# The load of X moved to ScalarE's queue, shared load semaphores, and one VectorE step moved a head earlier

### Which function is being tuned?

```python
for layer in range(DEPTH):                      # DEPTH = 2
    h = _rmsnorm(h_res, ln1_g[layer])
    (c_q, c_kv, k_rope, sb_q, sb_k, sb_v,
     df_q, df_k, df_v, gate_logits) = _split_cols(h @ w_in[layer], IN_SIZES)
    out_a = _softmax_attention(q, k, v_mla, MLA_QK ** -0.5)         # 8 heads, from c_q, c_kv, k_rope
    out_b = _stick_breaking_attention(sb_q, sb_k, sb_v)             # 8 heads
    q1, q2 = (_rope(_rmsnorm(d, qn), pos) for d in halves(df_q))
    k1, k2 = (_rope(_rmsnorm(d, kn), pos) for d in halves(df_k))
    o_c = _differential_attention(q1, q2, k1, k2, df_v, lam)        # 4 heads
    out_c = _rmsnorm(o_c, diff_out_norm_g[layer]) * (1.0 - lam_init)
    gates = sigmoid(gate_logits + gate_b[layer])
    merged = (gates[:, :, 0] * (out_a @ wb_a.T) + gates[:, :, 1] * (out_b @ wb_b.T)
              + gates[:, :, 2] * (out_c @ wb_c.T))
    h_res = h_res + merged @ w_out[layer]
    h_res = h_res + square(relu(_rmsnorm(h_res, ln2_g[layer]) @ w_ff1[layer])) @ w_ff2[layer]

# within stick breaking, for one head:
z = scores(q, k)
log_keep = where(mask, log_sigmoid(-z), 0.0)
suffix = cumsum(log_keep, reverse=True) - log_keep
out = where(mask, exp(log_sigmoid(z) + suffix), 0.0) @ v
```

### What was edited?

There are two parts. At the start, the two loads of X (halves x_loads[0] and x_loads[1]) are issued by ScalarE, between the load of ident and ones and the load of COLS, and no longer by SyncE, whose first issues are now those of the ring's weights. The semaphores of the ones and of COLS become one, and TensorE, VectorE and ScalarE wait for both loads on it (a count of 32). In the stick-breaking stage, the third step of rope_dk (the rotation of the keys) comes ahead of the two gate steps, and the step counts of h = 6 and h = 7 go from 4 and 7 to 5 and 6: the rotation is now taken at h = 6. On TensorE and ScalarE that step is empty.

```diff
--- before.py
+++ after.py
@@ -255,8 +255,7 @@
     WD, WM = sb("wdense", [P, 4, WSLOT], F32), sb("wmoe", [P, 6, WSLOT], F32)
 
     x_loads = [nc.alloc_semaphore(f"x_loaded{j}") for j in range(2)]
-    ones_load, cols_load = nc.alloc_semaphore("ones_loaded"), nc.alloc_semaphore("cols_loaded")
-    table_loads, later_loads = nc.alloc_semaphore("table_loads"), nc.alloc_semaphore("later_loads")
+    first_loads, table_loads, later_loads = [nc.alloc_semaphore(n) for n in ("first_loads", "table_loads", "later_loads")]
     dense = Ring(WD, 4, [nc.alloc_semaphore(f"dense_landed{s}") for s in range(4)])
     gates_landed = [[[nc.alloc_semaphore(f"gates_landed{u}_{s}_{L}") for s in range(4)] for u in range(2)] for L in range(DEPTH)]
     downs_landed = [[nc.alloc_semaphore(f"downs_landed{s}_{L}") for s in range(2)] for L in range(DEPTH)]
@@ -338,7 +337,7 @@
         return GATES[c // 12][:, c % 12:c % 12 + n, :]
 
 
-    BESIDE_MLA, BESIDE_SB, BESIDE_DF = (2, 1, 1, 1, 1, 1, 1, 1, 1), (4, 4, 4, 4, 4, 5, 4, 7, 6), (2, 2, 2, 1, 1)
+    BESIDE_MLA, BESIDE_SB, BESIDE_DF = (2, 1, 1, 1, 1, 1, 1, 1, 1), (4, 4, 4, 4, 4, 5, 5, 6, 6), (2, 2, 2, 1, 1)
 
     def asked(L):
 
@@ -356,7 +355,7 @@
     def beside_sb(dq, dk, dv, rope_dq, rope_dk, gate, dqt, dkt):
         yield from in_turn((dq, 6), (dk, 6), (rope_dq, 1), (gate, 1), (dv, 1), (gate, 1), (rope_dq, 1), (dv, 1), (gate, 1),
                            (dv, 1), (rope_dq, 1), (gate, 1), (dv, 1), (rope_dk, 1), (gate, 1), (rope_dk, 1), (dv, 1), (gate, 1),
-                           (dv, 1), (gate, 2), (rope_dk, 1), (dqt, 4), (gate, 2), (dkt, 4))
+                           (dv, 1), (rope_dk, 1), (gate, 2), (dqt, 4), (gate, 2), (dkt, 4))
 
     def even_order(gla, moba, heads, mq, mk, mv, gv, gg):
 
@@ -1335,7 +1334,7 @@
 
             layer_norm(("ffn ln", L), ("yt", L), y_turned())
 
-        te.wait_ge(ones_load, 16)
+        te.wait_ge(first_loads, 32)
         for L in range(DEPTH):
             first_layer(L)
         te.wait_ge(later_loads, 64)
@@ -2248,8 +2247,7 @@
         VE.up(ve.memset(EPSC[:, 1:2], LN_EPS))
         VE.up(ve.memset(EPSC[:, 2:3], 1.0))
         VE.up(ve.memset(EPSC[:, 3:4], 0.0), "eps")
-        ve.wait_ge(ones_load, 16)
-        ve.wait_ge(cols_load, 16)
+        ve.wait_ge(first_loads, 32)
         for L in range(DEPTH):
             first_layer(L)
         VE.mark("even h")
@@ -2766,14 +2764,16 @@
                 own_affine = [lambda c, part=part: col(f"ln_ffn_{part}_2", 8 * L + c) for part in "gb"]
                 layer_norm(("ffn ln", L), X2, *own_affine, "finished")
 
-        ac.dma_start(CST[:, 0:2 * P], io["const"][:, 0:2 * P]).then_inc(ones_load, 16)
-        ac.dma_start(COLS[:], io["cols"]).then_inc(cols_load, 16)
+        ac.dma_start(CST[:, 0:2 * P], io["const"][:, 0:2 * P]).then_inc(first_loads, 16)
+        for j in range(2):
+            ac.dma_start(X[:, 4 * j:4 * j + 4, :], io["xT"][:, 4 * j:4 * j + 4, :]).then_inc(x_loads[j], 16)
+        ac.dma_start(COLS[:], io["cols"]).then_inc(first_loads, 16)
         ac.preload_act_table_set("natural_log_exp_and_others")
         ac.wait_ge(VE.sem, VE.of("eps"))
         for j in range(2):
             ac.wait_ge(x_loads[j], 16)
             AC.up(act(SQX[:, 4 * j:4 * j + 4, :], X[:, 4 * j:4 * j + 4, :], Square), "x squared", j)
-        ac.wait_ge(cols_load, 16)
+        ac.wait_ge(first_loads, 32)
         for L in range(DEPTH):
             first_layer(L)
         ac.wait_ge(later_loads, 64)
@@ -2868,8 +2868,6 @@
         def tables():
 
             cut = CONST_AT["mb_add"][0]
-            for j in range(2):
-                sp.dma_start(X[:, 4 * j:4 * j + 4, :], io["xT"][:, 4 * j:4 * j + 4, :]).then_inc(x_loads[j], 16)
             load(2)
             sp.dma_start(CST[:, 2 * P:cut], io["const"][:, 2 * P:cut]).then_inc(table_loads, 16)
             sp.dma_start(ROWS[:], io["rows"].partition_broadcast(P)).then_inc(table_loads, 16)
```

### Where does the old version spend its time?

The page is one execution under the profiler, slowest core; times in us unless marked ns, Lnnn a source line. Parts: engine busy times, 40 slices in busy tenths (PEclk is TensorE's granted clock), DMA queues, the critical chain, the costliest instruction groups (busy, mean ns, idle before and its releaser), DMA issues.

```text
span 2803.1 us, 41965 instructions
## 1 busy us (share of the span) xinstructions
PE 2697.0 (96%) x16738; PEld 1933.9 (69%) x16738; DVE 1042.1 (37%) x2381; ACT 500.2 (18%) x1088; POOL 102.8 (4%) x98
## 2 busy tenths in 40 slices
PE   8999899999998999999999999998999899999998
PEld 6777778887787888878855555555888755555554
DVE  3456323323465223323343222223563353222223
ACT  3222211002232211001211111112233111111112
POOL 0000000000000000000010000000000010000000
PEclk9999999999999999999999999999999999999999
DMA  5232246663232366755379999996322389999995
GB/s 218 76 106 93 90 178 225 264 240 124 91 106 105 120 225 248 276 186 216 121 281 405 413 413 412 409 397 252 122 90 108 137 346 418 415 413 416 405 402 207
DMA packets 104994, 684.63 MB, mean 244 GB/s; under 512 B 17760, under 2 KB 19312, under 8 KB 24496
## 3 DMA queue, kind: packets, MB, share of 16 engines
q1 hardware_dynamic: 93328, 666.14, 60.5%
q0 software_dynamic: 11264, 16.54, 1.7%
q10 hardware_dynamic: 288, 0.31, 0.0%
HBM read 703.37 MB, written 4.19 MB: 252 GB/s over the span
## 4 chain that ended last, share of the span: by engine, by line
PE 89%; DVE 4%; DMA 3%; ACT 2%; issue 1%; SPq 0%; DVEq 0%; ACTq 0%
PE PS L492 84%; PE PS L497 5%; DMA wmoe<-in_experts 3%; ACT AR L2281 1%; ACT AR L2331 1%; DVE ST L1429 0%; DVE AR L1426 0%; ACT ST L2281 0%; DVE AR L1598 0%; ACT wmoe L2281 0%; DVE AR L1596 0%; DMA X<-in_xT 0%; DVE AR L1437 0%; DVE AR L1573 0%; ACT X L2281 0%
## 5 line engine op out<-in xcount | busy, mean ns | idle before, releaser
L492 PE MATMUL PS<-H,wdense 128*128 128x256 f32 (+1 forms) x3056 | 705.1, 391 | 9.3 <-DVE H L1461 3.6
L492 PEld LDWEIGHTS PS<-H,wdense 128*128 128x128 f32 x3056 | 582.6, 192 | 114.9 <-issue 11.4
L2281 ACT ACTIVATE AR<-PS 128x256 f32<-128x256 f32 (+7 forms) x515 | 228.5, 451 | 1499.2 <-PE PS L492 932.3
L492 PE MATMUL PS<-wmoe,AR 128*64 128x256 f32 (+2 forms) x3248 | 470.8, 444 | 7.6 <-issue 3.3
L492 PE MATMUL PS<-AR,wdense 128*128 128x256 f32 (+1 forms) x1920 | 433.4, 386 | 7.1 <-DVE AR L1648 2.9
L492 PEld LDWEIGHTS PS<-AR,wdense 128*128 128x128 f32 x1920 | 366.0, 191 | 70.7 <-issue 3.7
L492 PE MATMUL PS<-AR 128*128 128x512 f32 (+16 forms) x1604 | 367.7, 389 | 30.5 <-DVE AR L1437 12.9
L492 PEld LDWEIGHTS PS<-wmoe,AR 128*64 128x64 f32 (+1 forms) x3248 | 227.0, 137 | 208.9 <-issue 131.0
L492 PE MATMUL PS<-wdense,AR 128*64 128x256 f32 (+3 forms) x2384 | 287.6, 385 | 1.0 <-DVE AR L2137 0.9
L492 PEld LDWEIGHTS PS<-AR 128*128 128x128 f32 (+6 forms) x1604 | 186.9, 180 | 121.0 <-issue 84.8
L492 PEld LDWEIGHTS PS<-wdense,AR 128*64 128x64 f32 (+2 forms) x2384 | 175.5, 138 | 100.6 <-issue 18.4
(11 more groups left out here) (276 smaller groups left out, 1304.0 us busy)
## 6 DMA issues: line engine op xcount, KB each, us to landing
wmoe<-in_experts SPq DMA_DIRECT2D x262, 1024.0 KB, 12.0
wdense<-in_dense SPq DMA_DIRECT2D x176, 1024.0 KB, 4.8
wdense<-in_experts SPq DMA_DIRECT2D x140, 1024.0 KB, 13.9
wmoe<-in_ada SPq DMA_DIRECT2D x48, 1024.0 KB, 7.4
tokens<-AR POOLq DMA_DIRECT2D x4, 512.0 KB, 3.1
wdense<-in_dense SPq DMA_DIRECT2D x2, 768.0 KB, 9.6
wdense<-in_dense SPq DMA_DIRECT2D x2, 640.0 KB, 6.4
CST<-in_const SPq DMA_DIRECT2D x1, 1197.0 KB, 17.7
```

Source lines behind the costliest of these rows:

```text
L492: return te.matmul(out, lhsT, rhs, start=start, stop=stop, skip_group_check=True)
L2281: return ac.activation(dst, src, f, bias=bias, scale=scale)
```

### What were the times without the change?

| | us |
|---|---|
| time before, median of 3 runs (2804.47 to 2811.40) | 2804.84 |
| the profiled execution, its own time | 2804.47 |
| its span in the profile | 2803.1 |
| PE (TensorE matmul) busy | 2697.0 (96%) |
| PEld (TensorE weight load) busy | 1933.9 (69%) |
| DVE (VectorE) busy | 1042.1 (37%) |
| ACT (ScalarE) busy | 500.2 (18%) |
| POOL (GpSimd) busy | 102.8 (4%) |

### Did it help?

New time over old: 1.0094, so slower.

| | before, us | with the change, us | ratio, 95% interval |
|---|---|---|---|
| first comparison, medians | 2805.57 (4 runs) | 2834.52 (2826.72 to 2835.69, 4 runs) | 1.0094 [1.0075, 1.0112] |
| second comparison, medians | 2805.98 (13 runs) | 2833.09 (2821.07 to 2835.78, 5 runs) | 1.0103 [1.0086, 1.0120] |

The change costs 0.9 to 1.0%: 26 us in the first comparison (0.0094 of 2805.57; 21 to 31) and 29 us in the second (24 to 34). The forecast was 2820 us. The record lists 19 more executions of the changed kernel from the first session, outside the first row; all 23 lie between 2824.88 and 2840.22 us, with a median of 2833.91.

What follows compares the result with a forecast made beforehand. The prediction took TensorE to bound the kernel and summed 3.5 us (start), 11.2 us (rotation) and 0.5 us (clock) to about 15 us, or 2820 us, with a range of 2813 to 2826 us.

Steps and rivals of the forecast that it cites:

- the direction: Whole kernel: the change makes it slower; chance 0.89 for slower by over 0.3%, 0.08 within 0.3%, 0.03 faster.
- TensorE sets the time: Whole kernel: TensorE is busy for 96% of the span, so what counts is what makes it wait.
- The rotation: Stick breaking, h = 6: six VectorE operations (5.6 us) now delay a copy TensorE waits for, in two layers: +11.2 us.
- The start: Kernel start: TensorE also waits for COLS, queued behind X with weights alongside; start near 10 us (8.3 to 13), +3.5 us.
- The earlier weights: Kernel start: weights issued earlier on SyncE's queue bring nothing, since their first use waits for H.
- The clock: Longer stick-breaking pauses: may hold the granted clock low longer, for perhaps 1 us; 0.5 us in the sum.

### Why the prediction had the direction and the rotation right, and the size wrong

**The main cause.** The forecast was 2820 us (2813 to 2826), 15 us slower. The kernel with the change takes 26 to 29 us longer (ratios 1.0094 [1.0075, 1.0112] and 1.0103 [1.0086, 1.0120]). About 21 us of it are two direct delays of TensorE: its waits grew by 9.7 and 11.4 us, and in both profiles of the changed kernel its matmuls stand that much later at 1200 us (20.9 and 20.3 us). The first delay, 9.7 us, is the start: the first matmul begins at 16.14 instead of 6.44 us, because SyncE's weights and tables now run ahead of and beside X, and COLS (the gain columns), for which TensorE now also waits, is last on ScalarE's slowed queue. The second is the keys' rotation of 5.6 us, which VectorE now runs ahead of a copy that TensorE waits for, once in each of two layers: the two waits grew from 2.21 and 3.17 us to 7.92 and 8.89. The rest goes with a lower granted clock of TensorE, 0.9803 on the mean instead of 0.9838.

**TensorE sets the time: right.** The prediction said that only TensorE's waits count. TensorE is busy for 96% of the span, and with the change its idle time grew by 19.8 us (106.1 to 125.9).

**The rotation: right in mechanism and nearly in size.** The prediction read that the six operations (5.6 us) ran in the shadow of TensorE's gate products at h = 7 and would stand ahead of an already late copy at h = 6 (h counts the heads of the stick-breaking loop), for 11.2 us in two layers. The waits grew by 5.71 and 5.72 us, 11.4 in all. With this part alone the kernel had the same pauses, and the ratio was 1.0053 [1.0033, 1.0073]. The matmuls behind both pauses stood 12.6 us later in that run and 10.5 us later in the first profile of the whole change (4.6 and 5.9). The difference is the clock: the low clock that followed the short pause in the kernel before fell partly into the longer pause of the changed kernel in the first layer, and cost more in the second.

**The start: the step that failed.** The prediction put TensorE's start near 10 us (8.3 to 13), +3.5 us; it was 16.1, +9.7. The term was 6.2 us too small. The mechanism was named (COLS behind X on one queue, weights beside it on the other), but the term came from no sum of bytes, and was sized as if the weights took little of the rate. The DMA queues' packets and bytes in the first 16 us of the changed kernel (q10 is ScalarE's, q1 SyncE's) show what they took:

```profile
q1 hardware_dynamic: 639, 3.92, 63.5%
q10 hardware_dynamic: 576, 1.43, 24.7%
```

The two queues moved about as many packets (639 and 576), but a packet of SyncE's was bigger: 3.92 MB went by while ScalarE's queue moved its 1.43. So X, ones and COLS had 27% of the bytes (1.43 of 5.35). The Trainium skill (DMA: Bandwidth & Descriptors, "Queues, rings and completion order") says that each DMA engine takes turns between the queues that have work, packet by packet; the near-equal counts agree with it, though a packet of that page can hold several of the pieces that the profile counts. The sizes in the kernel before would have pointed to a much later start: the ones, the halves of X and COLS are four loads, and the first four on SyncE's queue are now 1,024, 640, 1,008 and 648 KB, or 3.4 MB. Load beside load that is 4.8 MB before COLS is in, and at the 405 GB/s of the stretch from 6.4 to 13 us of the kernel before this is 11.9 us of transfer behind the first 2 us in which almost nothing moved: an estimate of 14 us instead of 10, where 16.1 was measured. The trace bears out the pairing of loads: the fourth on SyncE's queue landed at 15.9 us and COLS, the fourth on ScalarE's, at 16.1. With all of SyncE's loads held until X had landed, the kernel took 2809.86 us beside 2808.48 (ratio 1.0005 [0.9995, 1.0014]) and X's loads landed in 4.3 us instead of 10.6: SyncE's weights and tables are the cause. ScalarE's queue is not slow by itself, and the shared semaphore costs 0.4 us at H's first product when X is on time. With X late but COLS on a semaphore of its own, TensorE ended its first sums at 17.6 us instead of 22.7, so 5.1 of the 9.7 us come through the shared semaphore and 4.6 through X. The earlier weights brought nothing, as predicted: their first use waits for H.

**The clock: the second term that was too small.** The prediction took perhaps 1 us for a clock that stays low longer behind the longer pause, and put 0.5 us into the sum. With the start at its measured 9.7 us the same sum gives 2826 us, so the start alone doesn't explain the 2834.5 us of the first comparison. What is left isn't a wait: two profiles of the changed kernel had the same waits, within 0.1 us for the three largest, and idle times of 125.9 and 125.7 us (106.1 before), but spans of 2832.8 and 2819.7 us with mean granted clocks of 0.979 and 0.986; TensorE's busy time made the difference (2706.9 and 2694.0 us). So one and the same code finds its low stretches of clock in different places from execution to execution. The Trainium skill (TensorE: Matmul & The Clock Gate, "What's actually happening") says that the monitor behind the clock gate runs freely, and that the same kernel therefore meets it at different points; the two profiles of the changed kernel agree with that.

It isn't scatter alone, though. The 28 executions of the changed kernel have a mean granted clock of 0.9803, the 45 of the kernel before one of 0.9838: lower by 0.0035, with a standard error of 0.0005. Among the executions timed on the same chip in the second comparison's session it was 0.9806 (5) and 0.9839 (23). Within either kernel an execution at a clock lower by 0.001 took 1.9 to 2.0 us longer. At the same mean clock the changed kernel is 17 to 18 us slower (2825.2 and 2807.0 us at 0.984), and over all executions 24.9 us (means of 2832.7 and 2807.8), so about 7 us go with the lower clock. Not all of the lower clock is a cost. In the first profile of the changed kernel 11.7 us at half clock fell into the two pauses, where TensorE was idle, and in the second about 7.8 us; that is 0.0021 and 0.0014 of the mean clock, and it cost nothing. What is left of the 0.0035 is 4 to 6 us of 2833, an estimate. With the 19.8 us by which TensorE's idle time grew this gives 24 to 26 us, beside the 24.9 us of the means and the 26 and 29 us of the two ratios.

**What stays open.** Which of the two parts lowers the clock in the working stretches, and how. With the rotation moved alone the mean clock was 0.9814 (5 executions), with the start alone 0.9828 (6), beside 0.9836 (22) of the kernel before. But the rotation's value holds the half clock in its pauses, and the start's differs by less than twice its standard error. The 4 to 6 us rest on the pauses of two profiles and on clocks recorded to 0.001.

### What carries over to other kernels?

When a load moves to another queue, ask what then comes first on the queue that it left: the queues share the same engines, so an order that one queue kept (X, then weights) is lost as soon as two queues run. Put the bytes that the first work needs ahead of everything, or hold the others back: here a wait until X had landed took all of the 9.7 us back but 0.4. An engine's step that has no work on the critical engine isn't free to move: look for the copy that stands behind it in its own queue, and for whether someone already waits for that copy. One semaphore for two loads makes every waiter wait for the later one.

### What did the runs show of the hardware that was not expected?

- The first 16 matmul instructions took 6.50 and 6.52 us in some executions and 5.29 and 5.68 us in others (those with only one of the two parts of the change), with the same work and nothing on TensorE ahead of them. Sixteen instructions of the same size, H's first products, took 3.9 us right behind them. So a start in the records can differ by 1.2 us with no change to it, and the view's granted clock of 1.00 there doesn't show it.
- A pause of 2.20 us on TensorE ahead of the router's products was followed by a clock of 0.55 in one execution and of 1.00 in another, for 6.78 or 4.01 us of the same 32 products.
- Two profiles of one kernel, with equal waits, were 13.1 us apart (0.5%). A single profile can't tell a difference of that size; the shifts of matched matmuls ahead of the first stretch that differs in clock can.
- The mean granted clock of a timed execution goes with its time: 1.9 to 2.0 us for each 0.001, in both kernels. Times compared at the same clock (2825.2 and 2807.0 us at 0.984) scatter far less than the 2821 to 2840 us that one kernel shows over all its executions.
